# Another order of loads at the front of an eight-core attention block, and five small moves of work behind it

### Which function is being tuned?

```python
shift, scale, gate = jnp.split(jax.nn.silu(c) @ w_ada + b_ada, 3, axis=-1)
h = _rms_norm(x, norm_g) * (1.0 + scale) + shift
(qa, ka, va, fa, za, qb, kb, vb, zb, ga, gb) = jnp.split(h @ w_in, offsets, axis=-1)
# branch A: 8 heads x 64, causal, every query sees all earlier tokens
qa, ka = _rms_norm(qa, fox_q_g), _rms_norm(ka, fox_k_g)
log_f = jax.nn.log_sigmoid(fa + b_forget)
ya = (_fox_attention(qa, ka, va, log_f) * jax.nn.silu(za)) @ w_o_fox
# branch B: 8 query heads, 2 key heads, a window of 128 tokens
qb, kb = _rms_norm(qb, swa_q_g), _rms_norm(kb, swa_k_g)
yb = (_swa_attention(qb, kb, vb, swa_sinks) * jax.nn.silu(zb)) @ w_o_swa
merged = jax.nn.sigmoid(ga) * ya + jax.nn.sigmoid(gb) * yb
x = x + gate * (merged @ w_out)
```

### Which lines change?

The load of block 0 goes behind the scale weights, that of block 1 and both row loads behind the key and value weights. The scale columns are made and used in two halves, the second in another bank, and `1 + scale` is folded into one operation. The high and low part of the forget weights, the split of block 1 and the first row root change their places on ScalarE and VectorE. In head 0, projection pieces 1 and 2 come one place earlier. The low part of unit 0 is shared by GpSimd and VectorE. The turn of the halo keys goes from behind unit 3 into its middle, and two splits of a later unit change their places. The last output unit is computed, added and stored one token block at a time.

```diff
         for k in range(KT):
             modulation(SCALE, k)
-            if k == 4:
-                sp.dma_start(own[:, 0], io["x_blocks"][ORDER[0]]).then_inc(own_in[0], 16)
-        rows(0)
+        sp.dma_start(own[:, 0], io["x_blocks"][ORDER[0]]).then_inc(own_in[0], 16)
         for k in range(KT):
             weights(k)
-            if k == 3:
-                sp.dma_start(own[:, 1], io["x_blocks"][ORDER[1]]).then_inc(own_in[1], 16)
+        sp.dma_start(own[:, 1], io["x_blocks"][ORDER[1]]).then_inc(own_in[1], 16)
+        rows(0)
         rows(1)
...
             for m in range(KT):
-                mm = nc.tensor.matmul(ps_ada[:, half * KT + m:half * KT + m + 1], ada_sum[:, m * P:(m + 1) * P], one[:], start=True, stop=True)
-            mm.then_inc(cols_done, 1)
+                out = ps_bias[:, m:m + 1] if half == SCALE and m >= KT // 2 else ps_ada[:, half * KT + m:half * KT + m + 1]
+                mm = nc.tensor.matmul(out, ada_sum[:, m * P:(m + 1) * P], one[:], start=True, stop=True)
+                if m == KT - 1 or (half == SCALE and m == KT // 2 - 1):
+                    mm.then_inc(cols_done, 1)
...
         act.wait_ge(mod_ready, 1)
-        nc.scalar.activation(WVh[:, :, 0:FOX_H], wfa[:], ACT.Copy).then_inc(f_w_ready, 1)
         for k in range(KT):
             weights_hi(k)
-            if k == 1:
-                act.wait_ge(made, 4)
-                row_root(0)
-            elif k == 5:
-                split_hi(1)
+            if k == 0:
+                act.wait_ge(mod_ready, 2)
+                nc.scalar.activation(WVh[:, :, 0:FOX_H], wfa[:], ACT.Copy).then_inc(f_w_ready, 1)
+        split_hi(1)
+        act.wait_ge(made, 4)
+        row_root(0)
         row_root(1)
...
-        dve.wait_ge(cols_done, 1)
-        steps.settle(nc.vector.tensor_tensor(ada[:, KT:], ps_ada[:, 0:KT], b_cols[:, KT:], ALU.add))
-        steps.settle(nc.vector.tensor_scalar(a[:], ada[:, KT:], 1.0, None, ALU.add))
-        steps.settle(nc.vector.tensor_tensor(a[:], a[:], ng, ALU.mult))
-        nc.vector.tensor_tensor(wfa[:], w_f, a[:].unsqueeze(2).to_broadcast([P, KT, FOX_H]), ALU.mult).then_inc(mod_ready, 1)
-        split_lo(0)
-        dve.wait_ge(f_w_ready, 1)
-        nc.vector.tensor_tensor(WVl[:, :, 0:FOX_H], wfa[:], WVh[:, :, 0:FOX_H].bitcast(F32), ALU.subtract).then_inc(f_w_ready, 1)
+        for part in range(2):
+            ks = slice(part * KT // 2, (part + 1) * KT // 2)
+            dve.wait_ge(cols_done, part + 1)
+            steps.settle(nc.vector.scalar_tensor_tensor(ada[:, ks], (ps_bias if part else ps_ada)[:, ks], 1.0, b_cols[:, KT:][:, ks], ALU.add, ALU.add))
+            steps.settle(nc.vector.tensor_tensor(a[:, ks], ada[:, ks], ng[:, ks], ALU.mult))
+            nc.vector.tensor_tensor(wfa[:, ks, :], w_f[:, ks, :], a[:, ks].unsqueeze(2).to_broadcast([P, KT // 2, FOX_H]), ALU.mult).then_inc(mod_ready, 1)
+            if part == 0:
+                split_lo(0)
         for k in range(KT):
             weights_lo(k)
-            if k == 2:
-                inverse(0)
-            elif k == 6:
-                split_lo(1)
+            if k == 0:
+                dve.wait_ge(f_w_ready, 1)
+                nc.vector.tensor_tensor(WVl[:, :, 0:FOX_H], wfa[:], WVh[:, :, 0:FOX_H].bitcast(F32), ALU.subtract).then_inc(f_w_ready, 1)
+        split_lo(1)
+        inverse(0)
         inverse(1)
...
+    def half_low(eng, a):
+        ks = slice(a * KT // 2, (a + 1) * KT // 2)
+        return eng.tensor_tensor(keep["Ul"][0][:, ks], keep["raw"][0][:, ks], keep["Uh"][0][:, ks].bitcast(F32), ALU.subtract)
...
             if h - 1 in NORMS:
                 pool.wait_ge(v_ready, h + 1)
+                if h == FOX_H - 1:
+                    pool.wait_ge(keep["u_hi"], 1)
+                    half_low(pool, 0).then_inc(keep["u_lo"][1], 1)
+                    pool.wait_ge(keep["u_lo"][1], 1)
                 norm_product(NORMS[h - 1])
 
-        pool.wait_ge(keep["u_hi"], 1)
-        pool.tensor_tensor(keep["Ul"][0][:], keep["raw"][0][:], keep["Uh"][0][:].bitcast(F32), ALU.subtract
-                           ).then_inc(keep["u_lo"][1], 1)
...
                 turn(h, LOW, 0)
                 piece(h, 0)
+                if h == 0:
+                    piece(h, 1)
                 turn(h, HIGH, 0)
                 turn(h, LOW, 1)
-                piece(h, 1)
+                piece(h, 1 if h else 2)
                 weigh(h, LOW, 0)
...
-                if more_pieces:
+                if more_pieces and h:
                     piece(h, 2)
...
+        dve.wait_ge(keep["u_hi"], 1)
+        half_low(nc.vector, 1).then_inc(keep["u_lo"][0], 1)
         collect(FOX_H - 1)
...
-        MIDWAY = {AT_TURN_K: spread_sums, AT_SCORE + 1: lambda: score(0, 1), AT_SCORE + 2: lambda: score(1, 1),
+        MIDWAY = {AT_TURN_K: spread_sums, AT_TURN_HALO: lambda: turn_keys(G_HALO), AT_SCORE + 1: lambda: score(0, 1), AT_SCORE + 2: lambda: score(1, 1),
...
             elif u == AT_TURN_HALO:
-                turn_keys(G_HALO)
                 score(0, 0)
...
+            act.wait_ge(keep["norms"][0], keep["norms"][1] * (g + 1))
             if g:
                 act.wait_ge(turned, (0, 2, 4, 5)[g])
...
-        act.wait_ge(keep["norms"][0], keep["norms"][1] * len(HEADS))
         split_hi(0)
         for u in range(UNITS):
-            if u + 2 < UNITS:
+            if u + 2 < UNITS and u != AT_WEIGH + 1:
                 unit_hi(u + 2)
...
                 low_part(1)
                 weights_hi(2)
+                unit_hi(u + 2)
...
-        LO_LATER = (AT_SCORE + 2, AT_WEIGH, U_OUT - 1)
+        LO_LATER = (AT_SCORE + 2, AT_WEIGH, AT_WEIGH + 1, U_OUT - 1)
...
                 weights_lo(2)
+                unit_lo(u + 2)
                 sums_of_both()
...
+                if u == UNITS - 1:
+                    for t in range(2):
+                        dve.wait_ge(p_done, q + 1 + t)
+                        nc.vector.tensor_tensor(o[n % 2][:, t, :], ps_o[:, 0:UNIT] if t else bank[:, 0, :], gate[:, cols], ALU.mult).then_inc(o_ready, 1)
+                        dve.wait_ge(o_ready, 2 * n + 2 * t + 1)
+                        nc.vector.tensor_tensor(o[n % 2][:, t, :], o[n % 2][:, t, :], x_own[:, t, cols], ALU.add).then_inc(o_ready, 1)
+                    continue
```

More of the change, by code:

```diff
@@ L349, in project @@
                 mk = keys(n, k)
+                if n == 0 and k == 0:
+                    pe.wait_ge(f_w_ready, 2)
                 mv = values(n, k)
@@ L422, in tensor @@
         columns(SCALE)
-        pe.wait_ge(f_w_ready, 2)
         for n in range(NB - 2):
@@ L651, in add @@
                 if half:
-                    dve.wait_ge(cols_done, half)
+                    dve.wait_ge(cols_done, 2)
                 nc.vector.tensor_scalar(ada_sum[:], w_ada[n][:], siluc[:, 0:1], None, ALU.mult).then_inc(ada_added, 1)
@@ L769, in vector @@
             add(SHIFT, k)
-        dve.wait_ge(cols_done, 2)
+        dve.wait_ge(cols_done, 3)
         steps.settle(nc.vector.tensor_tensor(shift[:], ps_ada[:, KT:], b_cols[:, 0:KT], ALU.add))
@@ L1364, in tail @@
     on_pool = lambda u: u == 0
-    lows_to = lambda u: sum(on_pool(n) == on_pool(u) for n in range(u + 1))
+    lows_to = lambda u: u + 1
     room = Room(nc, V_AT, H_AT)
@@ L1460, in sync @@
                 sp.dma_start(x_own[:], io["x_own"].rearrange("b p n -> p b n")).then_inc(late_in, 16)
-        for n in range(UNITS - U_OUT):
+        for n in range(UNITS - U_OUT - 1):
             sp.wait_ge(o_ready, 2 * (n + 1))
             sp.dma_start(out[:, :, n * UNIT:(n + 1) * UNIT].rearrange("b p n -> p b n"), o[n % 2][:]).then_inc(stored[n % 2], 16)
-        for done in stored:
-            sp.wait_ge(done, 16 * (UNITS - U_OUT) // 2)
+        n = UNITS - U_OUT - 1
+        for t in range(2):
+            sp.wait_ge(o_ready, 2 * n + 2 * (t + 1))
+            sp.dma_start(out[t, :, n * UNIT:(n + 1) * UNIT], o[n % 2][:, t, :]).then_inc(stored[n % 2], 16)
+        for done, count in zip(stored, (2, 3)):
+            sp.wait_ge(done, 16 * count)
     def gpsimd(pool):
@@ L1484, in by_token @@
                 bank = ps_p[q % NPJ][:, t, :]
+                if u == UNITS - 1 and t == 1:
+                    pe.wait_ge(o_ready, 1)
+                    bank = ps_o[:, 0:UNIT]
                 for k in range(KT):
@@ L1488, in by_token @@
                     mm = nc.tensor.matmul(bank, lo[:, k, :], Uh[u % NU][:, k, :], start=False, stop=k == KT - 1)
+                if u == UNITS - 1 and t == 0:
+                    mm.then_inc(p_done, 1)
             mm.then_inc(p_done, 1)
@@ L1534, in unit @@
         def unit(u):
-            pe.wait_ge(u_lo[on_pool(u)], lows_to(u))
+            pe.wait_ge(u_lo[0], lows_to(u))
+            if on_pool(u):
+                pe.wait_ge(u_lo[1], 1)
             q = FIRST[u]
```

### What does the profiler show before the change?

How to read it: one execution, slowest core, us unless ns; L and a number is a source line. 1 busy time by engine, 2 the same in 40 slices (tenths; PEclk the granted TensorE clock), 3 DMA queues, 4 the chain that set the end, 5 groups by cost and what they waited for, 6 DMA issues and landing times.

```text
span 518.4 us, 9853 instructions; the slowest of 8 cores (515.2 to 518.4 us)
## 1 busy us (share of the span) xinstructions
PE 468.1 (90%) x3341; PEld 434.4 (84%) x3341; DVE 328.6 (63%) x492; ACT 285.3 (55%) x535; POOL 52.1 (10%) x58
## 2 busy tenths in 40 slices
PE   0279989999999999999979989989998989989996
PEld 0268978889999999999859989979998989979996
DVE  3476695656654444434677567777756879887682
ACT  1093422565645446446576758777886554965320
POOL 0000000000000000002011155134243000000000
PEclk9998999999999999999989989999998999999899
DMA  7999521124423212211250753140179554623711
GB/s 220 337 331 335 181 81 42 58 75 152 163 90 115 84 42 81 82 42 35 97 167 1 164 125 125 43 123 11 73 231 328 199 204 131 238 81 122 245 40 43
DMA packets 24893, 69.16 MB, mean 133 GB/s; under 512 B 2090, under 2 KB 12778, under 8 KB 21626
## 3 DMA queue, kind: packets, MB, share of 16 engines
q1 hardware_dynamic: 24844, 68.53, 41.2%
HBM read 63.17 MB, written 1.18 MB: 124 GB/s over the span
## 4 chain that ended last, share of the span: by engine, by line
PE 69%; DVE 12%; issue 7%; ACT 7%; DMA 3%; SPq 1%; POOL 1%; DVEq 0%; ACTq 0%; POOLq 0%
PE bank L321 13%; PE bank L311 5%; PE bank L313 4%; PE bank L312 4%; PE bank L1056 3%; PE bank L367 3%; PE bank L1512 3%; DMA w_ada<-in_w_ada 3%; PE bank L1514 3%; PE bank L1513 2%; PE bank L1019 2%; PE bank L1038 2%; DVE w_sum L678 2%; PE bank L1020 2%; PE bank L1044 2%
## 5 line engine op out<-in xcount | busy, mean ns | idle before, releaser
L311 PE MATMUL bank<-WK_hi,x_hi 128*128 128x512 f32 x128 | 53.8, 421 | 5.1 <-DVE WV_lo L670 5.1
L321 PEld LDWEIGHTS bank<-WV_hi,x_hi 128*128 128x128 f32 x256 | 48.0, 192 | 10.3
L1281 DVE TENSOR_TENSOR Plo<-bank,Phi 128x512 fp32r<-128x512 f32 x48 | 32.6, 689 | 35.5 <-ACT Phi L1159 35.1
L321 PE MATMUL bank<-WV_hi,x_hi 128*128 128x256 f32 (+1 forms) x256 | 52.6, 288 | 0.0
L321 PE MATMUL bank<-WV_lo,x_hi 128*128 128x256 f32 (+1 forms) x256 | 52.2, 286 | 0.0
L321 PE MATMUL bank<-WV_hi,x_lo 128*128 128x256 f32 (+1 forms) x256 | 51.9, 284 | 0.0
L312 PE MATMUL bank<-WK_lo,x_hi 128*128 128x512 f32 x128 | 51.2, 400 | 0.0
L313 PE MATMUL bank<-WK_hi,x_lo 128*128 128x512 f32 x128 | 51.2, 400 | 0.0
L321 PEld LDWEIGHTS bank<-WV_lo,x_hi 128*128 128x128 f32 x256 | 40.1, 193 | 0.0
L321 PEld LDWEIGHTS bank<-WV_hi,x_lo 128*128 128x128 f32 x256 | 39.9, 192 | 0.0
L1512 PE MATMUL bank<-hH,U_hi 128*128 128x256 f32 x128 | 37.5, 293 | 1.9 <-POOL U_lo L1010 1.9
(11 more groups left out here) (310 smaller groups left out, 1341.8 us busy)
## 6 DMA issues: line engine op xcount, KB each, us to landing
raw<-in_w_units SPq DMA_DIRECT2D x16, 1024.0 KB, 6.1
w_ada<-in_w_ada SPq DMA_DIRECT2D x16, 512.0 KB, 10.9
x_row<-in_x_rows SPq DMA_DIRECT2D x16, 512.0 KB, 3.3
x_raw<-in_x_blocks SPq DMA_DIRECT2D x14, 512.0 KB, 4.2
unit_raw<-in_w_units SPq DMA_DIRECT2D x7, 1024.0 KB, 6.3
w_raw<-in_w_in SPq DMA_DIRECT2D x8, 512.0 KB, 18.2
w_gate<-in_w_ada SPq DMA_DIRECT2D x8, 512.0 KB, 4.6
Ka<-K SPq DMA_DIRECT2D x7, 512.0 KB
```

Of the source, the lines that this page charges most:

```text
L311: nc.tensor.matmul(out, hi, WKh[:, k, :], start=k == 0, stop=False)
L321: mm = nc.tensor.matmul(out, x, w[:, k, cols], start=opening and k == 0, stop=last and k == KT - 1)
L1281: nc.vector.tensor_tensor(Pl[:, :, at, :], ps_t[g % NT], Ph[:, :, at, :].bitcast(F32), ALU.subtract).then_inc(p_lo, 1)
```

### What were the times without the change?

| | |
|---|---|
| time, median of 3 runs | 521.03 us (519.11 to 525.23) |
| the profiled execution: time, span | 519.91 us, 518.4 us |
| spans of the eight cores | 515.2 to 518.4 us |
| busy: TensorE, VectorE, ScalarE, GpSimd | 468.1, 328.6, 285.3, 52.1 us |
| chain that ended last: TensorE, VectorE, ScalarE, DMA | 69%, 12%, 7%, 3% |
| DMA in the first five of 40 slices | 220, 337, 331, 335, 181 GB/s |
| first multiplication of block 0; its last step of eight begins | 28.86 us; 42.33 us |
| shift columns on TensorE begin | 62.97 us |

### What did the forecast say?

The front was taken as bound by loads, then by a chain through all engines; later TensorE loses little, in single waits. Gains of 3.4 us there and 4.0 us later sum to 7.4 us, giving 513.6 us, between 509.5 and 519.

### Faster or slower?

Change in run time: +0.65%.

The changed kernel took 524.44 us as the median of 22 runs, beside 519.14 us for the kernel before in the same comparison. The ratio is 1.0065, with a 95% interval of 1.0043 to 1.0086, so the change made the kernel slower by about 3.4 us (0.0065 of 519 us). The median span is 514.5 us before and 517.8 us after.

The account below looks back on a forecast made before the run.

Parts of the forecast that it names:

- block 0's load behind the scale weights: Front: moving block 0's own load there brings the last scale weights 1.6 us earlier, by 331 GB/s (an estimate).
- halving the columns: Front, scale columns on TensorE: frees the first weights some 1.8 us earlier, half of 3.56.
- the low part of block 1: Front, VectorE: this 1.22 us step leaves the path to the last step of block 0's weights.
- block 0 ends some 5 us sooner: Front: claimed combined effect of the load move, the halved columns and block 1's low part, some 5 us.
- 3.4 us of it remain: Front: gain left of some 5 us, as late row loads and queued shift loads pause transfers and delay shift sums.
- shift sums which come late: Front, VectorE: the shift sums come relatively later after the transfers pause; 3.4 us of gain expected to remain.
- that worst case: VectorE, in order, meets late shift sums, holds back block 2's low part by more than the front gains; ends at 523 us.
- the later parts are worth 4.0 us: Behind the front: unit 0's low part 1.3, head 0's exponentials 1.0, halo keys 0.8, last output 0.9 us.
- the shared low part of unit 0: Later parts: of TensorE's 1.9 us wait for unit 0's low part, 1.3 us counted as gain.
- The earlier pieces in head 0: Later parts: of the 1.9 us wait for head 0's high exponentials, 1.0 us counted as gain.
- The earlier turn of the halo keys: Later parts: of the 1.3 us wait for the halo keys, 0.8 us counted as gain.
- The last output by block: End of the kernel: halves two VectorE steps of 0.70 us and shortens the last store, 0.9 us.

### Why was the prediction wrong?

The forecast was 513.6 us, between 509.5 and 519, and faster; the kernel became slower by 0.65% (interval 0.43 to 0.86%). The main cause is the pause in the loads that the change itself makes at the front, that is, up to the bias products on TensorE. The first row load went behind the key and value weights; the second uses the same buffer and waits for the root of the first; and the shift loads stand behind it in SyncE's order. On core 4 the first shift load was issued at 41.43 us instead of 32.05, TensorE stood 8.06 us before block 2, and its granted clock was 0.53 in the 5.6 us behind. With a second buffer for that one load, so that neither it nor the shift loads wait for the root, the wait fell to 0.54 us, the front ended at 73.20 instead of 83.16 us, and the kernel took 0.9933 of the time before (0.9887 to 0.998) instead of 1.0065. With the late row load and its root alone in the kernel before, it took 1.0139 (1.0049 to 1.0229).

The sizes below that are not said to be of core 4 are differences of median spans, each over all cores that were granted a clock of 0.98 or more. Step by step:

- That block 0's load behind the scale weights brings the last of them 1.6 us earlier: the scale columns began 0.48 us earlier on core 4 (20.44 against 20.92 us), 1.0 us earlier in the median of the eight cores (20.7 against 21.7), and on core 4 1.5 to 2.2 us earlier than in two other kernels with the old order (21.90 and 22.65 us). Right in direction; the size differs from trace to trace.
- That halving the columns frees the weights 1.8 us earlier: VectorE's first scaling came at 22.39 instead of 24.57 us on core 4, 2.2 us, of which 0.48 is the step above. Right.
- That the low part of block 1, 1.22 us, leaves the path of block 0: block 0 took 13.79 instead of 15.15 us on core 4, 1.4 us less. Right.
- That block 0 ends some 5 us sooner: it ended at 40.17 instead of 44.01 us on core 4, 3.8 us, and 5.4 us sooner than in the kernel with the old front and the new later parts (45.55). Near.
- That 3.4 us of it remain: this is the step that failed. The prediction named the mechanism, the second row load waiting for the first one's root with the shift loads behind it, and took 1.6 us off for it. The second buffer alone brought 8.2 us (517.8 to 509.6 us), five times as much; on core 4, 4.8 us ahead at block 2 became 5.7 us behind at the shift columns. Three things were not added up: the root comes only after the late row load has landed (36.89 us), with a table load of 1.28 us in it; from the start of the pause, at 35 us, the loads need some 10 us to flow in full again; and TensorE, idle for 8.06 us, does the next half block in 8.14 instead of 5.67 us.
- What the front gains without the pause was also put too high: the new front with the second buffer is worth 2.7 us over the old one (512.3 to 509.6 us, both with the new later parts), not 5. Why less than the 3.8 to 5.4 us at the end of block 0 is left was not tried.
- That shift sums which come late would matter relatively little, and could only in the worst case hold back block 2's low part on VectorE: that worst case, put at 523 us and as the less likely side, is what happened. VectorE's order was not its root, though: with block 2's low part put ahead of the sums, 3.26 us of waiting stayed before the block and 4.63 us appeared before the shift columns.
- That the later parts are worth 4.0 us: about 2 us were seen, 2.2 us with the old front (514.5 to 512.3 us) and 1.8 us with the new one and the second buffer (511.4 to 509.6 us). On core 4, the shared low part of unit 0 (1.3 us predicted) is worth 0.8 us. The earlier pieces in head 0 (1.0 us) only changed the wait, from 1.9 us for the exponentials to 2.2 us for the pieces' own weights. The earlier turn of the halo keys (0.8 us) left its wait at 1.5 us, against 1.3. The last output by block (0.9 us) shortened the time from the last product to the end by 1.6 us, from 4.8 to 3.2. The units of the tail took 2.0 us more, of which about 1.0 us stays at an equal clock; where it comes from was not tried.

So the forecast was wrong by a term that it had seen and priced too low, 8.2 us against 1.6. Its other terms came to about half of what was predicted: for the later ones it took single waits as if each wait taken away came off the end.

### What carries over to other kernels?

Before a load is moved back in a queue, follow what its completion releases: here one buffer of 4 KB per partition tied a load, a square, a table load and a root into the order in which all later loads were issued. A load that waits ahead of others in an issuing order holds all of them. The kernel before had the same wait, 13 us of it, at no pause, since loads issued earlier were still flowing; it cost once the awaited load was the last of these. So such a load belongs early, behind the others, or in a buffer of its own; the first and the last were measured here, with median spans of 509.8 and 509.6 us. And a wait of TensorE is to be priced with the products behind it at the lower clock, 2.5 us for 8 us of idleness here.

### What did the runs show of the hardware?

The transfers did not come back at once after a pause: on core 4 the slices of 0.9 us behind the empty ones carried 18, 127, 364, 98, 139, 223 and 169 GB/s before they stayed near 300. And TensorE's clock also fell while it was busy: in the kernel before, core 4 was granted 0.81 from 480 to 492 us with TensorE busy for all of these 12 us. That alone is about 2.3 us (an estimate, 0.19 of 12 us), as much as all the later parts of this change together, so a stretch of two executions is compared at an equal clock or over many cores.
